# One block for the trunk step, another order behind the RG-LRU, and its gates in split fp32r matmuls

## The chip, the cores and the metric

The kernel runs on one core of a Trainium2 chip. The metric is the time of one execution on the device in microseconds. The kernel before took 1818.25 us (median of 3 runs, 1817.33 to 1819.15).

## The reference

One step of a one-layer streaming encoder in fp32, for a prompt of 1024 frames and 32 further frames of a running stream, 1056 tokens of width 1024 in all. The layer is a gated merge of two branches and then a mixture of experts:

```python
proj = xn @ w_in                                  # 1024 -> 8 * 1024: lx, lg, q, k, v, rg, ga, gb
xc = conv_b + sum(xp[:, j:j + L] * conv_w[j] for j in range(4))          # xp: lx behind 3 earlier rows
r = sigmoid(blockdiag(xc, lru_wa) + lru_ba)       # 8 blocks of 128 x 128
i = sigmoid(blockdiag(xc, lru_wx) + lru_bx)
a = exp(-8 * r * softplus(-lru_lambda)); mult = sqrt(1 - a * a)          # 1 at position 0
hs = scan(h = a * h + mult * i * xc)
y_lru = (gelu(lg) * hs) @ w_lru_o
y_ret = (silu(rg) * group_norm(retention(rope(q), rope(k), v))) @ w_ret_o
h = x + (sigmoid(ga) * y_lru + sigmoid(gb) * y_ret) @ w_out
h = h + moe(rms_norm(h))                          # top-1 of 4 groups, top-2 of its 8 SwiGLU experts
y = rms_norm(h)
```

It also returns the last conv rows, the LRU state and the retention state.

## The kernel before

**Arithmetic.** A product in which both factors are long is computed as three fp32r matmuls: each factor is split into a high half (a copy rounded to fp32r, by ScalarE, lines named `split_hi`) and a low half (the rest, a subtraction on VectorE, `split_lo`), and high x high, high x low and low x high are summed in PSUM (L248 to L250). Weights come in slices of 128 columns in two buffers (`s` = 0 and 1, `turn` counts), each slice gives a product of 3 column groups (352 tokens) x 8 k x 3 matmuls.

**Stages.** `start` (norm), `lru`, `gates` for ga, `retention`, `gates` for gb and `mixed` (output products of both branches, merged) run in one block of instruction streams; a second block holds `out_proj` and `experts`. Each stage has a program for each engine, and an engine runs the programs of the stages one after the other. Engines wait for each other on semaphores only; at the end of a block all of them meet, after SP has waited for every store (`all_stored`). The SBUF and PSUM of the first block's stages is handed to the second block's.

**lru** (L452) goes over 8 blocks n of 128 channels. TensorE computes the product of lg (buffer 1) and of lx (buffer 0) for the next block, and between its column groups the gates of block n: for each of 3 columns of xc (353 tokens) one fp32 matmul for r and one for i (L523), into two banks. VectorE evicts lx, does the convolution (`conv`), `split_lo`, `mult`, evicts lg, `split_lo`, `scan`. ScalarE does sigmoids, `split_hi`, Exp and Tanh (`decay`), Sqrt, `split_hi`, Gelu.

**gates** for ga (L698) has the same product form. The first slice's product is run by `lru`; the third slice's halves are made by `split_hi` ahead of the first Sigmoid on ScalarE, and by `split_lo` on VectorE behind the eviction of the first gate (L760), which itself stands behind the last `scan`.

**mixed** (L868) works in 8 pairs of 128-wide output blocks, with seven products per pair on quarters of the factors. In the last pair ScalarE copies the halves of weights (L1025) and three partial sums (L1202), VectorE adds, multiplies with the gate (L1244, L1247) and POOL adds the result to `merged` in DRAM (L969). SP has loaded w_out into SBUF during pair 5 (L953).

**out_proj** (L2061) goes over 9 tiles t of 128 tokens: `merged` is loaded (`load_m`, L2110), split (L2217, L2265), multiplied with w_out in two halves of 512 columns (L2170 to L2172), the residual x is loaded (`load_x`, L2119) and added (L2274), the sum turned by TensorE (L2181), and router logits computed (L2192). The halves of w_out are made at the start (L2251, L2309), and SP clears the first block's semaphores between the first loads and the load of tile 2. POOL scales the router's weights (L2148). What sets the order is the order in which the code is written: each engine's queue is strict.

## Time and profile before

| | |
|---|---|
| median of 3 runs | 1818.25 us |
| profiled execution | 1817.24 us |
| its span | 1815.5 us |
| mean granted TensorE clock | 0.984 |
| TensorE, VectorE, ScalarE, POOL busy | 96%, 68%, 49%, 12% |
| start and lru | 0 to 242 us |
| ga, retention, gb | 242 to some 890 us |
| mixed | to 1053 us |
| out_proj, first to last matmul | 1065 to 1188 us |
| experts | to the end |

The span runs from the first to the last instruction. A busy share is a mean over stages. In the table of windows further down, PEclk is the mean granted clock in that stretch as a share of 2.4 GHz; the other level is 1.2 GHz.

### The profile page before, as it was taken

To read this page: it belongs to the slowest core of one execution; us is meant where nothing else is said; L and a number is where in the kernel's file an instruction comes from. 1 tells how busy PE (TensorE), PEld (TensorE's weight loads), DVE (VectorE), ACT (ScalarE), POOL (GpSimd) and SP (SyncE) were. 2 spreads that over 40 slices of the span, in tenths; PEclk is the share of its full clock that TensorE was granted. 3 is DMA by queue.
4 is the path that set the end of the run, shared out by engine and by line. 5 is a ranking of instruction groups with operands and counts; after the bars stand their busy time and mean duration, and the time that the engine had idled before them with its cause. 6 is when DMAs were issued, how large, how long until landed. Compare 5 with 4: busy or idle time off the path is not lost. (4 is left out here: it accounts for less than half of the span.)

```text
span 1815.5 us, 26495 instructions
## 1 busy us (share of the span) xinstructions
PE 1750.6 (96%) x10261; PEld 1522.8 (84%) x10261; DVE 1230.9 (68%) x1593; ACT 882.0 (49%) x993; POOL 220.1 (12%) x146
## 2 busy tenths in 40 slices
PE   8999999999999999999999979989999999999993
PEld 6999989999999999999999968847777777777772
DVE  8777664356545556455667642458888888999886
ACT  6456552222322222223434232237887878788875
POOL 0000000000000000000000120023232332333231
PEclk9999999999999999999999989989999999999997
DMA  4111127311111111114779866458999999999994
GB/s 159 38 42 53 53 107 302 125 50 38 35 38 38 38 49 32 40 27 154 272 249 341 225 181 245 171 228 322 375 382 388 383 386 373 383 382 391 384 344 153
DMA packets 158441, 362.03 MB, mean 199 GB/s; under 512 B 12321, under 2 KB 107777, under 8 KB 131720
## 3 DMA queue, kind: packets, MB, share of 16 engines
q1 hardware_dynamic: 144648, 315.92, 47.3%
q0 software_dynamic: 12832, 31.80, 7.0%
q10 hardware_dynamic: 864, 12.98, 1.7%
q8 instruction: 65, 1.06, 0.2%
q14 instruction: 32, 0.26, 0.0%
HBM read 308.72 MB, written 61.34 MB: 204 GB/s over the span
## 5 line engine op out<-in xcount | busy, mean ns | idle before, releaser
L248 PE MATMUL job_ps<-parts,w_hi 128*128 128x352 f32 x1488 | 495.8, 333 | 6.4 <-DVE w_lo L233 4.4
L250 PE MATMUL job_ps<-parts,w_lo 128*128 128x352 f32 x1488 | 479.0, 322 | 0.0
L249 PE MATMUL job_ps<-parts,w_hi 128*128 128x352 f32 x1488 | 478.4, 321 | 0.0
L248 PEld LDWEIGHTS job_ps<-parts,w_hi 128*128 128x128 f32 x1488 | 280.3, 188 | 10.6 <-DVE w_lo L233 4.7
L249 PEld LDWEIGHTS job_ps<-parts,w_hi 128*128 128x128 f32 x1488 | 281.0, 189 | 2.6
L250 PEld LDWEIGHTS job_ps<-parts,w_lo 128*128 128x128 f32 x1488 | 280.1, 188 | 0.0
L2893 DVE TENSOR_TENSOR ex_raw_lo<-ex_raw,ex_w_hi 128x2048 fp32r<-128x2048 f32 x88 | 200.0, 2284 | 11.0 <-ACT ex_w_hi L2758 10.8
L2758 ACT ACTIVATE ex_w_hi<-ex_raw 128x2048 fp32r<-128x2048 f32 x88 | 168.8, 1918 | 51.8 <-PE ex_y L2627 23.9
L227 ACT ACTIVATE w_hi<-w_raw 128x1024 fp32r<-128x1024 f32 x62 | 65.2, 1051 | 191.5 <-PE job_ps L250 123.6
L969 POOL DMA_DIRECT2D merged<-rstd x8 | 7.1, 892 | 1018.1 <-DVE rstd L1247 1018.1
L2893 DVE TENSOR_TENSOR u_lo<-u,ex_w_hi 128x2048 fp32r<-128x2048 f32 x52 | 118.3, 2286 | 13.0 <-ACT ex_w_hi L2758 10.8
L2893 DVE TENSOR_TENSOR raw_more_lo<-raw_more,ex_w_hi 128x2048 fp32r<-128x2048 f32 x52 | 118.2, 2285 | 10.5 <-ACT ex_w_hi L2758 10.5
L2758 ACT ACTIVATE ex_w_hi<-u 128x2048 fp32r<-128x2048 f32 x52 | 99.5, 1917 | 33.5 <-PE ex_y L2627 14.7
L2758 ACT ACTIVATE ex_w_hi<-raw_more 128x2048 fp32r<-128x2048 f32 x52 | 99.5, 1917 | 30.0 <-PE ex_up L2627 12.7
L2625 PE MATMUL ex_gate<-ex_w_hi,ex_x_hi 128*96 128x512 f32 x260 | 103.9, 400 | 2.4 <-DVE ex_x_lo L2899 1.3
L2625 PE MATMUL ex_up<-ex_w_hi,ex_x_hi 128*96 128x512 f32 x260 | 104.0, 400 | 0.0
L2627 PE MATMUL ex_gate<-ex_w_hi,ex_x_lo 128*96 128x512 f32 x260 | 103.9, 400 | 0.0
L2627 PE MATMUL ex_up<-ex_w_hi,ex_x_lo 128*96 128x512 f32 x260 | 102.8, 395 | 0.0
L2625 PE MATMUL ex_y<-ex_w_hi,ex_h_hi 128*96 128x512 f32 x248 | 99.4, 401 | 0.0
L2538 POOL DMA_INDIRECT ex_rows<-xf_rows,h_row x32 | 93.3, 2914 | 38.6 <-POOL h_row L2526 22.8
L2627 PE MATMUL ex_y<-ex_w_hi,ex_h_lo 128*96 128x512 f32 x248 | 97.5, 393 | 0.0
L233 DVE TENSOR_TENSOR w_lo<-w_raw,w_hi 128x1024 fp32r<-128x1024 f32 x62 | 75.8, 1222 | 23.1 <-ACT w_hi L227 20.2
(359 smaller groups left out, 3441.8 us busy)
## 6 DMA issues: line engine op xcount, KB each, us to landing
ex_raw<-in_w_chunks SPq DMA_DIRECT2D x88, 1024.0 KB, 10.2
u<-in_w_chunks SPq DMA_DIRECT2D x52, 1024.0 KB, 9.4
raw_more<-in_w_chunks SPq DMA_DIRECT2D x52, 1024.0 KB, 9.5
w_raw<-in_w_in SPq DMA_DIRECT2D x64, 512.0 KB, 4.3
parts_lru<-lp_stage SPq DMA_DIRECT2D x4, 2112.0 KB, 9.9
gates_lru<-gate SPq DMA_DIRECT2D x8, 528.0 KB, 5.6
gates_ret<-gate SPq DMA_DIRECT2D x8, 528.0 KB, 5.8
parts_ret<-mx_parts_early SPq DMA_DIRECT2D x2, 2112.0 KB, 8.0
```

Of the source, the lines that this page charges most:

```text
L227: act.activation(M.w_hi[s][:], M.w_raw[s][:], ACT.Copy).then_inc(M.hi_done[s], 1)
L233: dve.tensor_tensor(M.w_lo[s][:], M.w_raw[s][:], M.w_hi[s][:].bitcast(F32), ALU.subtract).then_inc(M.split_done[s], 1)
L248: pe.matmul(out, M.w_hi[s][:, k, :], x_hi[:, k, cols], start=(k == 0), stop=False)
L249: pe.matmul(out, M.w_hi[s][:, k, :], x_lo[:, k, cols], start=False, stop=False)
L250: mm = pe.matmul(out, M.w_lo[s][:, k, :], x_hi[:, k, cols], start=False, stop=(k == KD - 1))
L969: pool.dma_start(merged[b][:, cols], tile[o % RING], accum_op=ALU.add).then_inc(put[o % RING], 16)
L2538: pool.indirect_dma_start(out=xe[b][0:SLOTS, :], out_offset=None, in_=xf_rows, in_offset=bass.IndirectOffsetOnAxis(ap=row[e % ROWS][:], ax ...
L2625: pe.matmul(out, a_hi, b_hi, start=first, stop=False)
L2627: return pe.matmul(out, a_lo, b_hi, start=False, stop=last)
L2758: act.activation(w_hi[n % SPLIT][:], raw[n % RAW], ACT.Copy).then_inc(hi_done, 1)
L2893: dve.tensor_tensor(w_lo[n % RAW], raw[n % RAW], w_hi[n % SPLIT][:].bitcast(F32), ALU.subtract).then_inc(lo_done, 1)
```

## The change

**Gates of the LRU.** The gate weights and xc are split into halves, and each fp32 matmul becomes three fp32r matmuls; the columns are 354, 354 and 352 wide, over a 1060th column that is filled once. ScalarE makes the high halves (`conv_hi`: for block n+1 behind `decay(n)`), VectorE the low ones (`conv_lo`: behind `split_lo(0)`, ahead of `mult`). TensorE waits for `gates_lo`.

**Behind the LRU.** On ScalarE the high half of ga's third slice comes directly behind the last sigmoids. On VectorE the eviction of ga's first gate comes ahead of the last `mult`, and the low half of the third slice behind it, ahead of the last `scan`.

**One block.** Both blocks become one, so engines no longer meet between `mixed` and `out_proj`. In the last pair of `mixed`, SP loads 6 of the 8 k slices of `merged` for tile 0, and ScalarE and VectorE make halves of w_out and of those slices; TensorE runs these 6 slices of tile 0 (both column halves) directly behind the last pair, then the other two. SP clears the semaphores only when tile 0's first half, the router's scaled weights and tile 1's halves are done. Some tensors are laid out in another order so that what is written early does not overlap what is still read. The diff, cut to its core:

```diff
         wg = sb("w_gates", [P, 2, P])
+        wg_hi, wg_lo = (sb(f"w_gates_{n}", [P, 2, P], F32R) for n in ("hi", "lo"))
+        GW = (354, 354, 352)
+        xc_hi, xc_lo = (sb(f"conv_out_{n}", [P, sum(GW)], F32R) for n in ("hi", "lo"))
         wg_in = sem("wg_in")
+        xc_edge = sem("xc_edge")
+        gates_hi, gates_lo = sem("gates_hi"), sem("gates_lo")
...
         def gates(n):
             if n:
-                sp.wait_ge(gate_done, n * (2 * CT))
+                sp.wait_ge(gates_lo, 2 * n)
             for g, name in enumerate(("lru_wa", "lru_wx")):
                 sp.dma_start(wg[:, g, :], A[name][0, n, :, :]).then_inc(wg_in, 16)
 
...
     def tensor(pe):
         def gates(n, c):
             if c == 0:
-                pe.wait_ge(wg_in, n * 32 + 32)
-                pe.wait_ge(xc_done, n + 1)
+                pe.wait_ge(gates_lo, 2 * n + 2)
+            at = slice(c * CG, c * CG + GW[c])
             for g in range(2):
                 if n or c:
                     pe.wait_ge(gate_free[g], n * CT + c)
-                pe.matmul(pg[g][:, 0:CG], wg[:, g, :], xc[n % 2][:, c * CG:(c + 1) * CG],
-                          start=True, stop=True).then_inc(gate_done, 1)
+                out = pg[g][:, 0:GW[c]]
+                pe.matmul(out, wg_hi[:, g, :], xc_hi[:, at], start=True, stop=False)
+                pe.matmul(out, wg_hi[:, g, :], xc_lo[:, at], start=False, stop=False)
+                pe.matmul(out, wg_lo[:, g, :], xc_hi[:, at], start=False, stop=True).then_inc(gate_done, 1)
 
         for n in range(KD):
             if n:
...
+                    act.activation(dst[:, c * CG:end], pg[g][:, 0:end - c * CG], ACT.Sigmoid,
                                    bias=R.par[:, n + bias:n + bias + 1]).then_inc(gate_free[g], 1)
+
+        def conv_hi(n):
+            act.wait_ge(wg_in, n * 32 + 32)
+            act.activation(wg_hi[:], wg[:], ACT.Copy).then_inc(gates_hi, 1)
+            if n == 0:
+                act.wait_ge(xc_edge, 1)
+            act.wait_ge(xc_done, n + 1)
+            act.activation(xc_hi[:, 0:XC], xc[n % 2][:], ACT.Copy).then_inc(gates_hi, 1)
 
         def decay(n):
             act.wait_ge(gate_free[0], n * CT + CT)
...
         gelu(0)
+        conv_hi(0)
         for n in range(KD):
             sigmoids(n)
+            if n == LAST:
+                p.next_rounding(act)
             if n < LAST:
                 J.split_hi(act, 0, n + 2)
             decay(n)
+            if n < LAST:
+                conv_hi(n + 1)
             act.wait_ge(m2_done, n + 1)
             act.activation(mu[:], mu[:], ACT.Sqrt).then_inc(mult_out, 1)
             if n < LAST:
...
 
+        def conv_lo(n):
+            dve.wait_ge(gates_hi, 2 * n + 1)
+            dve.tensor_tensor(wg_lo[:], wg[:], wg_hi[:].bitcast(F32), ALU.subtract).then_inc(gates_lo, 1)
+            dve.wait_ge(gates_hi, 2 * n + 2)
+            dve.tensor_tensor(xc_lo[:, 0:XC], xc[n % 2][:], xc_hi[:, 0:XC].bitcast(F32), ALU.subtract).then_inc(gates_lo, 1)
+
...
         conv(0)
+        dve.wait_ge(xc_done, 1)
+        for x in (xc_hi, xc_lo):
+            dve.tensor_copy(x[:, XC:], xc[0][:, XC - 1:XC]).then_inc(xc_edge, 1)
         J.split_lo(dve, 1, 1)
+        conv_lo(0)
         softplus(dve)
         for n in range(KD):
             if n < LAST:
...
                 conv(n + 1)
                 J.split_lo(dve, 0, n + 2)
+                conv_lo(n + 1)
+            if n == LAST:
+                p.next_eviction(dve)
             mult(n)
+            if n == LAST:
+                p.next_difference(dve)
             if n < LAST:
                 for c in range(CT):
                     gate_input(dve, n + 1, c)
...
             before.after_first_gate(act)
         for i in range(KD + (1 if following else 0)):
-            if i + 2 < len(products):
+            if i + 2 < len(products) and (before or i):
...
         for i in range(KD + (1 if following else 0)):
-            if i in gate_of and not (before and i == 0):
+            if i in gate_of and i:
                 gate_input(dve, gate_of[i])
             if i not in gate_of:
                 p.first_values(dve)
-            if i + 2 < len(products):
+            if i + 2 < len(products) and (before or i):
                 J.split_lo(dve, *products[i + 2][0])
             if i in gate_of:
...
     p.first_gate = lambda dve: gate_input(dve, 0)
+    p.third_hi = lambda act: J.split_hi(act, *products[2][0])
+    p.third_lo = lambda dve: J.split_lo(dve, *products[2][0])
     p.stored = lambda eng: (eng.wait_ge(stored[0], 16 * KD // 2), eng.wait_ge(stored[1], 16 * KD // 2))
     p.stored_first = lambda eng: (eng.wait_ge(stored[0], 16), eng.wait_ge(stored[1], 16))
...
             for i in range(4):
                 o = 4 * p + i
+                if p == PAIRS - 1 and i == 3:
+                    for b in range(RING):
+                        sp.wait_ge(stored[b], 16 * KEPT // RING)
+                        sp.wait_ge(put[b], 16 * (KEPT // RING - 1))
+                    sp.wait_ge(x_done[1], 3 * p + 2)
+                    prog.out_proj.early_load(sp)
                 if i == 2 and p + 2 < PAIRS:
...
                 load_part(act, 3)
+            if p == PAIRS - 1:
+                act.wait_ge(z_done[1], 2 * p + 1)
+                prog.out_proj.weights_hi(act, range(0, 3))
             keep_x(p, 2, ra)
+            if p == PAIRS - 1:
+                prog.out_proj.weights_hi(act, range(3, 4))
+                prog.out_proj.early_hi(act)
+                prog.out_proj.weights_hi(act, range(4, KD - 1))
+                act.wait_ge(y_done[1], 2 * p + 2)
+                prog.out_proj.weights_hi(act, range(KD - 1, KD))
             if leaving:
                 load_part(act, 4)
                 lru_hi(act, 2)
...
                 weights_sums(dve, p + 1)
+            if p == PAIRS - 1:
+                prog.out_proj.weights_lo(dve, range(0, 2))
             out(p, 1, Z, z_done, 1, z_out, ra, 3)
+            if p == PAIRS - 1:
+                prog.out_proj.weights_lo(dve, range(2, 3))
+                prog.out_proj.early_lo(dve)
             if p + 1 < PAIRS:
                 weights_lo(dve, p + 1, 0)
             out(p, 2, Y, y_done, 2, y_out, ra, 3)
...
                 weights_lo(dve, p + 1, 1)
+            if p == PAIRS - 1:
+                dve.wait_ge(y_done[1], 2 * p + 2)
+                prog.out_proj.weights_lo(dve, range(3, 4))
             out(p, 3, Z, z_done, 2, z_out, rb, 2)
 
-    p = Programs(sync, gpsimd, tensor, scalar, vector)
...
+    def bank_free(pe, half):
+
+        if half == 0:
+            pe.wait_ge(copied[1], 3 * PAIRS)
+        else:
+            pe.wait_ge(y_out[0], 2 * PAIRS)
+
+    prog = p = Programs(sync, gpsimd, tensor, scalar, vector)
+    p.bank_free = bank_free
...
         w_hi = sb("w_hi", [P, KD, D], F32R)
-        w_lo = sb("w_lo", [P, KD, D], F32R)
+        w_lo_at = sb("w_lo", [P, KD, D], F32R)
+        w_lo = [w_lo_at[:, (5, 6, 7, 4, 0, 1, 2, 3)[k], :] for k in range(KD)]
...
 
-        load_m(0)
+        sp.dma_start(m_raw[0][:, KE:, :], m_view[:, KE:, span(0)]).then_inc(m_in[0], 16)
         load_m(1)
         for t in range(XR):
             load_x(t)
         sp.dma_start(H.const[:], A["const_small"]).then_inc(H.const_in, 16)
+        sp.wait_ge(out_done[0], 1)
+        sp.wait_ge(rt_scaled, 1)
+        sp.wait_ge(m_hi_done, 2)
+        sp.wait_ge(m_lo_done, 2)
         for s in R.spent:
             sp.sem_clear(s)
         sp.sem_inc(R.cleared, 1)
...
 
-        for t in range(NTILE + 1):
+        def first_tile():
+            out = [po[half][:, :] for half in range(2)]
+            pe.wait_ge(m_early_lo, 1)
+            for half in range(2):
+                p.bank_free(pe, half)
+                for k in range(KE):
+                    if half == 0:
+                        pe.wait_ge(w_lo_done, k + 1)
+                    at = slice(half * 512, half * 512 + 512)
+                    pe.matmul(out[half], m_hi[0][:, k, :], w_hi[:, k, at], start=(k == 0), stop=False)
+                    pe.matmul(out[half], m_hi[0][:, k, :], w_lo[k][:, at], start=False, stop=False)
+                    pe.matmul(out[half], m_lo[0][:, k, :], w_hi[:, k, at], start=False, stop=False)
+            pe.wait_ge(m_lo_done, 1)
+            pe.wait_ge(w_lo_done, KD)
+            for half in range(2):
+                at = slice(half * 512, half * 512 + 512)
+                for k in range(KE, KD):
+                    pe.matmul(out[half], m_hi[0][:, k, :], w_hi[:, k, at], start=False, stop=False)
+                    pe.matmul(out[half], m_hi[0][:, k, :], w_lo[k][:, at], start=False, stop=False)
+                    mm = pe.matmul(out[half], m_lo[0][:, k, :], w_hi[:, k, at], start=False, stop=(k == KD - 1))
+                mm.then_inc(out_done[half], 1)
+
+        first_tile()
+        for t in range(1, NTILE + 1):
             if t < NTILE:
                 project(t, 0)
             if t == 1:
...
             act.wait_ge(m_in[b], 16 * (t // 2) + 16)
+            if t == 0:
+                act.activation(m_hi[b][:, KE:, :], m_raw[b][:, KE:, :], ACT.Copy).then_inc(m_hi_done, 1)
+                return
             if t >= 2:
...
 
-        def weights(ks):
-            for k in ks:
-                dve.wait_ge(w_hi_done, k + 1)
-                dve.tensor_tensor(w_lo[:, k, :], w_raw[k], w_hi[:, k, :].bitcast(F32),
-                                  ALU.subtract).then_inc(w_lo_done, 1)
-
+        weights_lo(dve, range(4, KD))
+        split(0)
         dve.memset(H.logits[:], 0.0).then_inc(init, 1)
-        weights(range(0, 3))
-        split(0)
-        weights(range(3, KD))
         dve.wait_ge(rt_in, 80)
...
 
+    def weights_hi(act, ks):
+
+        act.wait_ge(R.w_out_in, 16 * KD)
+        for k in ks:
+            act.activation(w_hi[:, k, :], w_raw[k], ACT.Copy).then_inc(w_hi_done, 1)
+
+    def weights_lo(dve, ks):
+
+        for k in ks:
+            dve.wait_ge(w_hi_done, k + 1)
+            dve.tensor_tensor(w_lo[k], w_raw[k], w_hi[:, k, :].bitcast(F32), ALU.subtract).then_inc(w_lo_done, 1)
+
+    def early_load(sp):
+
+        sp.dma_start(m_raw[0][:, 0:KE, :], merged.rearrange("k p t -> p k t")[:, 0:KE, span(0)]).then_inc(m_early_in, 16)
+
+    def early_hi(act):
+
+        act.wait_ge(m_early_in, 16)
+        act.activation(m_hi[0][:, 0:KE, :], m_raw[0][:, 0:KE, :], ACT.Copy).then_inc(m_early_hi, 1)
+
+    def early_lo(dve):
+
+        dve.wait_ge(m_early_hi, 1)
+        dve.tensor_tensor(m_lo[0][:, 0:KE, :], m_raw[0][:, 0:KE, :], m_hi[0][:, 0:KE, :].bitcast(F32),
+                          ALU.subtract).then_inc(m_early_lo, 1)
+
     p = Programs(sync, gpsimd, tensor, scalar, vector)
+    p.weights_hi, p.weights_lo, p.early_load, p.early_hi, p.early_lo = weights_hi, weights_lo, early_load, early_hi, early_lo
     p.projected = lambda eng: eng.wait_ge(out_done[1], NTILE)
...
```

In the place of the two blocks, one block runs for each engine the programs of `stages`, on SP then `all_stored`, and then those of `out_proj` and `experts`; `ru.next_rounding`, `ru.next_eviction` and `ru.next_difference` are `ga.third_hi`, `ga.first_gate` and `ga.third_lo`. `bank_free` waits until the PSUM bank that tile 0 is summed in has been read by the last pair.

## Rows read from the trace of the kernel before

**Rows 1.** The page's busy times: us, share of the span, instructions.
```profile
PE 1750.6 (96%) x10261; PEld 1522.8 (84%) x10261; DVE 1230.9 (68%) x1593; ACT 882.0 (49%) x993; POOL 220.1 (12%) x146
```
**Rows 2.** TensorE's waits: who waited for whom, us in total, times, longest.
```profile
PE op_out L2170 <- DVE op_m_lo L2265: 12.7, 1, 12.7
PE job_ps L248 <- DVE w_lo L233: 4.4, 1, 4.4
```
**Rows 3.** Timeline, TensorE, 230 to 236 us: start, duration, engine, line, operation.
```profile
230.62 1.35 PE L523 MATMUL lru_pg<-conv_out,w_gates 128*128 128x353 f32 x4
231.96 0.33 PE L249 MATMUL job_ps<-parts,w_hi 128*128 128x352 f32 x1
...
235.63 1.35 PE L523 MATMUL lru_pg<-conv_out,w_gates 128*128 128x353 f32 x4
```
**Rows 4.** Timeline of a steady block of the LRU, 129 to 160 us.
```profile
134.88 0.49 DVE L590 TENSOR_TENSOR conv_in<-job_ps,rstd 128x320 f32<-128x320 f32 x1 [4.53 <-PE job_ps L250]
139.97 1.16 ACT L553 ACTIVATE tanh_la<-r_gate,lam_pos 128x1059 f32<-128x1059 f32 x1
141.60 1.25 DVE L649 TENSOR_TENSOR mult<-decay_a 128x1059 f32<-128x1059 f32 x1
151.15 1.35 PE L523 MATMUL lru_pg<-conv_out,w_gates 128*128 128x353 f32 x4
```
**Rows 5.** Timeline of the LRU's first block, 40 to 75 us.
```profile
46.34 1.22 DVE L233 TENSOR_TENSOR w_lo<-w_raw,w_hi 128x1024 fp32r<-128x1024 f32 x1
48.88 1.35 PE L523 MATMUL lru_pg<-conv_out,w_gates 128*128 128x353 f32 x4
```
**Rows 6.** Timeline behind the LRU, 240 to 285 us; brackets: idle before, released by.
```profile
248.91 1.09 ACT L564 ACTIVATE mult<-mult 128x1059 f32<-128x1059 f32 x1 [1.43 <-DVE mult L652]
257.88 0.66 PE L248 MATMUL job_ps<-parts,w_hi 128*128 128x352 f32 x1 [4.38 <-DVE w_lo L233]
271.88 1.06 ACT L227 ACTIVATE w_hi<-w_raw 128x1024 fp32r<-128x1024 f32 x1 [8.51 <-PE job_ps L250]
```
**Rows 7.** Windows: busy us of PE, PEld, DVE, ACT, POOL; granted clock; DMA share, GB/s.
```profile
258.00:264.00 6.00, 6.00 (x25) 6.00 (x26) 4.71 (x6) 5.25 (x6) 0.00 (x0) 0.64 0.68 213
...
1066.00:1072.00 6.00, 6.00 (x17) 4.60 (x17) 6.00 (x6) 3.90 (x5) 2.12 (x1) 0.56 0.99 322
```
**Rows 8.** Timeline around the blocks' meeting, 1024 to 1110 us, by engine.
```profile
1044.17 0.63 ACT L1025 ACTIVATE w_hi<-w_raw 128x512 fp32r<-128x512 f32 x1 [2.54 <-PE job_ps L1135]
1059.78 2.95 ACT L2251 ACTIVATE op_w_hi<-u 128x1024 fp32r<-128x1024 f32 x3 [12.30 <-DVE h_logits L2312]
...
1053.43 0.43 DVE L1247 TENSOR_TENSOR gate<-gate 128x264 f32<-128x264 f32 x1
...
1054.16 0.86 POOL L969 DMA_DIRECT2D merged<-gate  x1 [2.07 <-DVE gate L1247]
1069.88 2.96 POOL L2148 TENSOR_TENSOR op_w_router<-op_w_router,par 128x288 f32<-128x288 f32 x1 [6.61 <-DMA h_bias<-in_b_router_expert]
...
1059.28 1.00 SPq L2110 DMA_DIRECT2D op_m_raw<-merged  x2
1062.27 0.76 SPq L2125 DMA_DIRECT2D h_const<-in_const_small  x1
1068.11 0.38 SPq L2110 DMA_DIRECT2D op_m_raw<-merged  x1
```
**Rows 9.** From issue to landing: stores into merged, loads of merged, loads of x.
```profile
DMA to landing us min/median/max: 4.1/4.1/4.2
DMA to landing us min/median/max: 3.8/7.3/8.4
DMA to landing us min/median/max: 9.6/9.8/10.5
```
**Rows 10.** Timeline, TensorE, the output projection's first matmuls of tiles 0 and 2.
```profile
1065.55 0.80 PE L2170 MATMUL op_out<-op_w_hi,op_m_hi 128*128 128x512 f32 x1 [12.68 <-DVE op_m_lo L2265]
...
1092.74 0.48 PE L2170 MATMUL op_out<-op_w_hi,op_m_hi 128*128 128x512 f32 x1
```

## The prediction before the run

> **What bounds the kernel now.** I read the busy times first, then what TensorE waited for, then the timeline around the edits. TensorE is busy for 96% of the span [rows 1], so time is gained only by giving it less work or by closing a gap in its row. Its waits name the two gaps that this change touches: 12.7 us ahead of the output projection (L2170) and 4.4 us ahead of a gate product (L248) [rows 2]. Behind each gap the granted clock is at its lower level for a while (mean 0.64 and 0.56 of 2.4 GHz) [rows 7], so a gap costs more than its length. The profiled execution took 1817.24 us, 1.0 below the median of the runs, 1818.25; the sum goes against the former and I add 1.0 at the end.
>
> **The gates' matmuls.** A column of the big product is 24 fp32r matmuls. From the second of them (231.96) to the next pair of gate matmuls (235.63) there are 23 steps, so one takes 3.67/23 = 0.160 us. From the pair's start (230.62) to that second matmul 1.34 us pass; less the 0.16 of the first, a pair (two fp32 matmuls, recorded as four) costs 1.18 [rows 3]. The change makes it six fp32r matmuls of at most 354 columns: 6 x 0.160 x 354/352 = 0.97. No row shows this width, but the nearest is the 352-column product itself; at worst the pair stays at 1.18, at best 6 x 354/2400 = 0.885 (one column a cycle). I take 0.97: 24 pairs (8 blocks, 3 columns) x 0.21 gives **5.2 us less** (0 to 7.1).
>
> By the row, one fp32 matmul takes 1.18/2 = 0.59, four times 353/2400. The Trainium skill (FP8 and Floating Point Precision, TensorE Precision Notes) says that true FP32 takes four passes, and the row agrees; by passes alone, three for four, the saving would be 24 x 0.295 = 7.1. The product's own rows stay short of a column a cycle, so the term stays at 5.2.
>
> What feeds these matmuls grows: per block ScalarE copies the gate weights (128x256) and conv_out (128x1059), VectorE subtracts both. By the nearest rows that is 0.4 + 1.09 [rows 6] and 0.4 + 1.25 [rows 4]. In a steady block ScalarE ends the tanh at 141.1, so the copies end at 142.6. VectorE is free of split_lo at 141.6, so xc_lo is ready at about 143.9; mult began at 141.6 before. TensorE asks for it at 151.15: 7 us of cover [rows 4]. What is queued behind the waiting conv_lo on VectorE (mult, gate_input, split_lo, scan) moves by 1 to 2.3 us, and VectorE waited 4.5 us for the last column of the next block in any case [rows 4]. Cost: nothing; with that cover gone, each us late would be paid up to 8 times. Only the first block has none: conv(0) ends at 46.3; two one-column copies (0.1 each, 0.4 at most), split_lo(1,1) (1.22) and the two subtractions (1.65) end at 49.4, where TensorE asked at 48.7 [rows 5]. **0.65 us more** (0.3 to 1.5). softplus, queued behind, is needed only by decay(0), behind three more columns.
>
> **VectorE's order behind the LRU.** TensorE waits from 253.5 to 257.88 for w_lo of the third gate product, which VectorE writes behind the scan and an eviction; ScalarE's half of it stood behind the Sqrt [rows 6]. After the change ScalarE makes that half (1.06) ahead of decay(7), which moves decay, mult and Sqrt by as much: mult's end from 248.9 to 249.95 [rows 6]. VectorE evicts the first gate while it waits for decay anyway, and subtracts from 249.95 to 251.2, under the Sqrt. Needed at 253.5: 2 us of cover. What is late next is the scan, by 1 us, and behind it the next product's eviction and split, 2.6 us of work due 11.5 after 253.5. The wait goes, and so does the slow clock behind it: the product that began at 257.88 was over when ScalarE went on at 271.88 [rows 6], 18.4 after the one before, where 72 x 0.160 = 11.5 is its full rate. **6.85 us less** (4.4 to 6.9).
>
> **The transition.** Before: VectorE's last multiply ends at 1053.86, its accumulating store goes out at 1054.16 [rows 8] and lands 4.2 later [rows 9], the block ends, SP loads from 1059.28, the halves of w_out and merged follow, and TensorE starts at 1065.55 after 12.68 idle: it stopped at 1052.87. Tile 2 starts at 1092.74 [rows 10]; the gain is measured there.
>
> After, in the last pair: ScalarE from 1044.17 (0.63, then) three halves of w_out (2.95 by the row of three, to 1047.8), two copies of x (0.4 each, to 1048.5), a half, 6/8 of tile 0 (0.8, to 1050.3), four more halves (to 1054.2) [rows 8]. VectorE, free at 1045.5: two halves (1.22 each, to 1048.3), out 1 (four times 0.43, to 1050.0), a half and 6/8 of tile 0 (to 1052.1), out 2 (to 1053.8), a half (to 1055.0), out 3 to 1056.6: **its last multiply comes 2.7 us later**, and with it the last store. TensorE is not held in the pair: out 1 frees the second bank at 1049.8, needed by the last 12 matmuls (0.120 each) at 1051.4. From 1052.9 it has the 36 matmuls of 6/8 of tile 0 (0.160 x 512/352 = 0.232 each, 8.4); it waits some 2 us for VectorE's fifth half (1057.8) and is through at 1064.
>
> The rest hangs on the last store: out at 1056.9, landed at 1061.1. No block ends, so the 0.9 from landing to load goes. SP sends the last 2/8 of tile 0 (128 KB; 0.9 to 3.8 us by the 512 KB rows, I take 3), tile 1, three of x. Tile 0 is through at 1067.9. Tile 1 landed 8.4 and x 9.6 us after its issue [rows 9] with 512 KB ahead; with 128 KB ahead I take 1.2 off (3.8 is the most): 1068.8 and 1070.4. Splitting tile 1 (1.06 + 1.22) and the first half of tile 0's residual add (0.7), queued behind it on VectorE, end at 1071.8: TensorE idles another 4 us. Two routes then lead to tile 2.
> (i) TensorE: 48 matmuls (11.1), the turns and the logits. Before, 96 matmuls, these and the slow clock took 1092.74 - 1065.55 = 27.2 [rows 10]; 22.3 are the matmuls at full rate, some 2.6 the slow clock (5.7 us at half rate, by the 0.56 [rows 7]), which leaves 2.3. So 1071.8 + 13.4 = 1085.2, up to 1087.8 if the clock falls again.
> (ii) SP: the clearing of semaphores now waits for tile 1's halves (1071.1) and for POOL's router product, which ended at 1072.8 [rows 8] and moves with the issue of its loads, 2 us, to 1070.8. The clears took from 1063.0 to 1068.1 [rows 8]: 5.1. Tile 2's load goes out at 1076.2, lands 7.3 later (the median; 3.8 to 8.4 [rows 9]), is copied by ScalarE (1.06) ahead of its two copies of tile 0's turned rows (1.1), for which the logits (1.5) wait: tile 2 at 1087.2.
> I take (ii), the later: 1092.74 - 1087.2 = **5.5 us less** (0 to 15). Tile 3's load follows at 1077 and is needed at 1100, so it is covered.
>
> Sum: -5.2 + 0.65 - 6.85 - 5.5 = -16.9: 1800.3 against the profiled execution, **1801.3** beside the median. All behind it is bound by TensorE and moves along.
>
> **Rivals.**
> 1. The slow clock lasts. TensorE works in short stretches between 1055 and 1072; if it stays at 1.2 GHz (512/1200 = 0.427 a matmul) until tile 1's first half is over, tile 0 ends at 1073.3, that half at 1083.6, and tile 2 starts at 1091.5. The transition gives 1.2: 1805.6. For it: the clock was low behind a wait of 4.4 us [rows 2, 7]. Against it: the short waits here are about 2, 1 and 4, and TensorE runs for 4 us between them. The Trainium skill (TensorE: Matmul & The Clock Gate, A second HAM failure mode: psum-queue depth-cycling) describes short idles between groups of matmuls that bring the clock down again and again, which speaks for this rival; no row of before shows such a pattern.
> 2. The wait only moves: tile 2's load or x is 5 us later than I have it. Transition nothing: 1807. For it: five loads share the queue, and x landed up to 10.5 after its issue [rows 9]; against it: less stands ahead of them than before.
> 3. The transition closes: loads land near 3.8 and TensorE runs on from 1052.87: tile 2 at 1052.87 + 27.2 - 2.6 = 1077.5, 15.2 gained: 1791.6. Against it: route (ii) has 5.1 of clears that no load shortens.
> 4. The gates gain nothing (a pair stays at 1.18 for what no row shows): 1806.5.
> 5. Slower: conv_lo becomes the bound of the LRU. It waits on ScalarE behind decay, and holds mult, split_lo and the scan. If the gates had to wait d for it in all 8 blocks, 8d is paid; from d = 2.1 the whole gain is gone, at d = 3 the time is 1825. It must come 9 us later than worked out, three times what the four added instructions of a block take together, so little speaks for it.
>
> **How the numbers follow.** Forecast 0.56 (own range 1797 to 1804), rival 1 0.12, 2 0.08, 3 0.10, 4 0.05, 5 0.09, half of which stops within 0.2% of before. The range, 1794 to 1808, leaves out rivals 3 and 5, 19 in 100. A change under 0.2% (3.6 us) can't be told from none here. So faster 0.91, same 0.045, slower 0.045.
>
> **What would show it.** Gates: column starts 0.2 us closer in 24 places, and one wait of 0.6 ahead of the first pair; a wait in each block is rival 5. Behind the LRU: no wait ahead of the third gate product, and the full clock from 250 to 270. Transition: in place of the 12.7 us, waits of about 2, 1 and 4, the last for h_done behind x or tile 1; SP's load of tile 2 some 5 us behind tile 1's halves. I am wrong if the time is outside 1794 to 1808, and right for the wrong reason if the transition closes while the gates' pairs stay as they are.

## The result, and the profile after

The changed kernel takes **1805.41 us** (median of 4 runs, 1803.11 to 1805.57) where the kernel before takes 1817.79 (4 runs): a ratio of 0.9931, 95% interval 0.9916 to 0.9945. That is 12.4 us less, where 16.9 were forecast. The profiled execution after took 1805.57, its span is 1803.8 (before 1815.5).

TensorE's busy time and its waits after (who waited for whom, us in total, times, longest), from the page and the view of waits:

```profile
PE 1747.5 (97%) x10309; PEld 1528.1 (85%) x10309; DVE 1242.0 (69%) x1612; ACT 890.9 (49%) x1010; POOL 216.1 (12%) x146
...
PE job_ps L1175 <- DVE w_lo L1084: 4.8, 2, 2.8
PE op_out L2286 <- DVE op_m_lo L2358: 3.5, 1, 3.5
PE op_out L2278 <- DVE op_w_lo L2425: 1.8, 2, 1.7
PE lru_pg L529 <- ACT r_gate L551: 1.5, 1, 1.5
PE job_ps L1175 <- issue: 1.0, 1, 1.0
PE lru_pg L529 <- DVE conv_out_lo L668: 0.2, 1, 0.2
```

Both waits of [rows 2] are gone: nothing stands ahead of a gate product any more, and 12.7 us ahead of the output projection became 1.8 + 3.5. But two waits are new (r_gate 1.5, issue 1.0), and that for w_lo in the mixed stage grew from 2.2 (0.9 and 1.3) to 4.8.

To place the gain, I compare the start of the same instruction in both timelines. After (ScalarE behind the third gate product and at the end of the mixed stage, TensorE at tile 2):

```profile
262.61 1.06 ACT L227 ACTIVATE w_hi<-w_raw 128x1024 fp32r<-128x1024 f32 x1 [3.22 <-issue]
...
1039.86 0.63 ACT L1069 ACTIVATE w_hi<-w_raw 128x512 fp32r<-128x512 f32 x1 [2.54 <-PE job_ps L1179]
...
1082.04 0.48 PE L2244 MATMUL op_out<-op_w_hi,op_m_hi 128*128 128x512 f32 x1
```

Against 271.88 [rows 6], 1044.17 [rows 8] and 1092.74 [rows 10] this gives, with one more pair at the end of gb's products (828.96 and 819.09):

| stretch | us after less before | forecast |
|---|---|---|
| start, LRU, to the third gate product | -9.3 | -11.4 |
| ga, retention, gb | -0.6 | 0 |
| mixed | **+5.6** | 0 |
| transition, to tile 2 | -6.4 | -5.5 |
| the rest, to the span's end | -1.0 | 0 |
| sum | -11.7 | -16.9 |

The surprise is the mixed stage: nothing in it was changed before its last pair, and it gives back over half of what was gained ahead of it.

**The LRU.** TensorE's row of the pair that stood in [rows 3], after:

```profile
228.81 0.32 PE L529 MATMUL lru_pg<-conv_out_hi,w_gates_hi 128*128 128x354 f32 x1
...
229.79 0.32 PE L248 MATMUL job_ps<-parts,w_hi 128*128 128x352 f32 x1
```

A pair takes 0.98 where it took 1.18. The third block, after, by VectorE, ScalarE and TensorE:

```profile
92.77 1.26 DVE L668 TENSOR_TENSOR conv_out_lo<-conv_out,conv_out_hi 128x1059 fp32r<-128x1059 f32 x1 [0.55 <-ACT conv_out_hi L560]
93.94 1.25 DVE L676 TENSOR_TENSOR mult<-decay_a 128x1059 f32<-128x1059 f32 x1
...
97.70 1.09 ACT L585 ACTIVATE mult<-mult 128x1059 f32<-128x1059 f32 x1 [3.66 <-DVE mult L679]
103.45 0.56 ACT L551 ACTIVATE r_gate<-lru_pg,par 128x354 f32<-128x354 f32 x1
...
104.06 0.43 PE L529 MATMUL lru_pg<-conv_out_hi,w_gates_hi 128*128 128x354 f32 x1 [1.46 <-ACT r_gate L551]
```

and before, ScalarE and TensorE:

```profile
94.70 1.09 ACT L564 ACTIVATE mult<-mult 128x1059 f32<-128x1059 f32 x1 [1.42 <-DVE mult L652]
100.45 0.56 ACT L543 ACTIVATE r_gate<-lru_pg,par 128x353 f32<-128x353 f32 x1
...
103.16 1.35 PE L523 MATMUL lru_pg<-conv_out,w_gates 128*128 128x353 f32 x4
```

VectorE's mult now stands behind conv_lo, so ScalarE's Sqrt (L585) comes 3.0 later, and with it the gelu, two table loads and the next block's first sigmoid, which frees the PSUM bank for the second column. Before, that sigmoid ended 2.2 ahead of TensorE's need; now it ends 1.4 behind it. The other blocks keep some slack.

Behind the LRU the windows (columns as in [rows 7]) show the full clock where it was 0.64, and the low level around the transition:

```profile
253.00:264.00 11.00, 11.00 (x71) 11.00 (x70) 9.70 (x9) 6.15 (x6) 0.00 (x0) 1.00 0.59 220
...
1062.00:1069.00 7.00, 6.24 (x15) 4.89 (x16) 3.27 (x5) 1.30 (x2) 0.12 (x1) 0.51 0.70 268
```

**The transition**, after, by engine (the counterparts of [rows 8, 10]), and from issue to landing of tile 0's last two eighths and of x:

```profile
1052.13 0.85 POOL L1013 DMA_DIRECT2D merged<-gate  x1 [1.91 <-DVE gate L1300]
...
1071.03 0.38 SPq L2182 DMA_DIRECT2D op_m_raw<-merged  x1
...
1061.83 0.42 ACT L2313 ACTIVATE op_m_hi<-op_m_raw 128x256 fp32r<-128x256 f32 x1 [12.47 <-DMA op_m_raw<-merged]
1075.29 1.06 ACT L2317 ACTIVATE op_m_hi<-op_m_raw 128x1024 fp32r<-128x1024 f32 x1 [3.52 <-DMA op_m_raw<-merged]
...
1053.03 0.50 PE L2278 MATMUL op_out<-op_w_hi,op_m_hi 128*128 128x512 f32 x1 [1.69 <-DVE op_w_lo L2425]
1062.76 0.79 PE L2286 MATMUL op_out<-op_w_hi,op_m_hi 128*128 128x512 f32 x1 [3.54 <-DVE op_m_lo L2358]
...
op_m_raw<-merged SPq DMA_DIRECT2D x1, 128.0 KB, 5.5
op_h_tile<-in_x_prompt SPq DMA_DIRECT2D x3, 512.0 KB, 7.7
```

**The mixed stage.** TensorE's waits in it, after:

```profile
879.05 0.39 PE L1175 MATMUL job_ps<-mx_parts_early,w_hi 128*128 128x264 f32 x1 [2.84 <-DVE w_lo L1084]
898.30 0.37 PE L1175 MATMUL job_ps<-parts,w_hi 128*128 128x264 f32 x1 [0.97 <-issue]
976.56 0.39 PE L1175 MATMUL job_ps<-parts,w_hi 128*128 128x264 f32 x1 [1.95 <-DVE w_lo L1084]
...
976.00:981.00 5.00, 4.44 (x24) 4.44 (x24) 5.00 (x6) 0.39 (x1) 0.80 (x1) 0.66 1.03 300
```

(the last line is of the view of windows, columns as in [rows 7]) and before:

```profile
886.98 0.39 PE L1131 MATMUL job_ps<-mx_parts_early,w_hi 128*128 128x264 f32 x1 [0.88 <-DVE w_lo L1040]
982.50 0.39 PE L1131 MATMUL job_ps<-parts,w_hi 128*128 128x264 f32 x1 [1.31 <-DVE w_lo L1040]
```

2.0 + 1.0 + 0.6 us more waiting, and 3.4 us at the lower clock behind the last of them (1.7 by half the rate) make 5.3 of the 5.6.

The chain behind the first wait leads back to a store: w_lo waits for ScalarE, which waits for the first early part's store to land (parts_ret, 2112 KB). ScalarE sits idle for it 7.83 us before and 9.80 after:

```profile
861.93 1.97 ACT L990 ACTIVATE mx_parts_early<-u 128x2112 fp32r<-128x2112 f32 x1 [7.83 <-DMA parts_ret<-mx_parts_early]
...
854.01 1.97 ACT L1034 ACTIVATE mx_parts_early<-u 128x2112 fp32r<-128x2112 f32 x1 [9.80 <-DMA parts_ret<-mx_parts_early]
```

The view of DMA transfers over that store, before and after (queue: packets, MB, share; then the issue, KB, median us to landing):

```profile
q1 hardware_dynamic: 288, 2.70, 83.0%
...
parts_ret<-mx_parts_early SPq DMA_DIRECT2D x1, 2112.0 KB, 7.4
```

```profile
q1 hardware_dynamic: 288, 2.70, 67.5%
q8 instruction: 1, 0.02, 0.6%
...
parts_ret<-mx_parts_early SPq DMA_DIRECT2D x1, 2112.0 KB, 9.4
```

One packet of the instruction queue lies in the store after the change, and none before. The packets of this queue follow each other every 257 TensorE instructions on average, before and after alike (but for some 365 us ahead of 790, of which the traces hold none), so it carries TensorE's code. The packets of the trace after, at the store's end (start, ns, queue, bytes; data packets of the other engines and 13 writes like those shown are left out):

```
850.54 1025  hardware_dynamic 16896
...
851.51    9  hardware_dynamic     4
...
851.56  961  instruction      16384
...
851.67    9  hardware_dynamic     4
852.51  995  hardware_dynamic 16896
853.50    9  hardware_dynamic     4
```

Fifteen of the sixteen DMA engines post their last 4 bytes by 851.67. The sixteenth takes the 16 KB of code first, then its last data packet (0.995 us, where a data packet of this store takes 0.63 elsewhere), and posts at 853.50: the store lands 2 us late for one packet on one engine. The trace does not name the engines; that these packets share one is read from the times, as each starts when the one ahead of it ends. So the start of the code packet, 6.94 us after the store's issue, need not be the time at which it was asked for: the data packet ahead of it is slow already (1.025 us). The Trainium skill (DMA: Bandwidth & Descriptors, Why a DMA increments its semaphore by 16 and not by 1) says that the engines of one DMA finish independently and that only the full count means that all data has landed; these packets agree. The Trainium skill (Runtime: NRT & Kernel Launch, Instruction fetch mechanics) says that an engine's instructions are refilled in blocks of 16 KiB, 256 instructions, over a DMA queue of their own, and that the cost is mostly hidden. The size agrees for this queue (16384 bytes; a second instruction queue in the trace moves 8192 at a time). Hidden from the fetching engine it may be, but here another transfer pays 2 us.

That made a theory, **D**: the gates' part makes TensorE's code longer (six fp32r matmuls a pair for two fp32: 95 instructions of 64 bytes ahead of the mixed stage), so a code packet falls into a store that it missed before. Rivals: **B**, chance of one execution; **C**, the one block or its layout; **E**, the gates' own tiles or work.

### The profile page after: what moved, and what is told of

Same layout as the page of the kernel before. It is cut to its first block, busy times and chain, and to the rows that moved or that the text cites. A ratio compares the mean times of both kernels' runs of the same rounds, so it can differ in the third digit from the quotient of the medians.

```text
span 1803.8 us, 26627 instructions
## 1 busy us (share of the span) xinstructions
PE 1747.5 (97%) x10309; PEld 1528.1 (85%) x10309; DVE 1242.0 (69%) x1612; ACT 890.9 (49%) x1010; POOL 216.1 (12%) x146
## 4 chain that ended last, share of the span: by engine, by line
PE 87%; DVE 4%; DMA 4%; ACT 2%; issue 2%; SPq 0%; POOL 0%; POOLq 0%; ACTq 0%; DVEq 0%
PE job_ps L248 12%; PE job_ps L250 12%; PE job_ps L249 12%; PE ex_gate L2742 3%; PE ex_gate L2744 3%; PE ex_gate L2743 3%; PE ex_up L2744 3%; PE ex_up L2743 3%; PE ex_up L2742 3%; PE ex_y L2742 3%; PE ex_y L2744 3%; PE ex_y L2743 3%; PE job_ps L1175 2%; PE job_ps L1179 2%; PE job_ps L1177 2%; PE op_out L2244 2%
## 5 line engine op out<-in xcount | busy, mean ns | idle before, releaser
L3010 DVE TENSOR_TENSOR ex_raw_lo<-ex_raw,ex_w_hi 128x2048 fp32r<-128x2048 f32 x88 | 200.0, 2284 | 10.8 <-ACT ex_w_hi L2875 10.7
L3010 DVE TENSOR_TENSOR u_lo<-u,ex_w_hi 128x2048 fp32r<-128x2048 f32 x52 | 118.3, 2286 | 11.4 <-ACT ex_w_hi L2875 9.1
L3010 DVE TENSOR_TENSOR raw_more_lo<-raw_more,ex_w_hi 128x2048 fp32r<-128x2048 f32 x52 | 118.2, 2285 | 10.5 <-ACT ex_w_hi L2875 10.3
L2875 ACT ACTIVATE ex_w_hi<-raw_more 128x2048 fp32r<-128x2048 f32 x52 | 99.6, 1917 | 30.1 <-PE ex_up L2744 12.4
## 6 DMA issues: line engine op xcount, KB each, us to landing
ex_raw<-in_w_chunks SPq DMA_DIRECT2D x88, 1024.0 KB, 10.5
```

The source lines that it names most:

```text
L2875: act.activation(w_hi[n % SPLIT][:], raw[n % RAW], ACT.Copy).then_inc(hi_done, 1)
L3010: dve.tensor_tensor(w_lo[n % RAW], raw[n % RAW], w_hi[n % SPLIT][:].bitcast(F32), ALU.subtract).then_inc(lo_done, 1)
```

## The experiments

**1 to 4. What recurs, and which part brings it.** Four kernels on one chip, 16 runs of the kernel before beside them (1817.81). after_again is the changed kernel as it is. gates_alone puts the new LRU into the kernel before; gates_and_order adds the new order behind it; no_gates is the changed kernel with the old gates:

```diff
 # gates_alone: the kernel before, with the diff's lru() less its three p.next_* calls
-                pe.matmul(pg[g][:, 0:CG], wg[:, g, :], xc[n % 2][:, c * CG:(c + 1) * CG],
+                pe.matmul(out, wg_hi[:, g, :], xc_hi[:, at], start=True, stop=False)
...
 # gates_and_order: gates_alone, and
+            ru.next_rounding, ru.next_eviction, ru.next_difference = ga.third_hi, ga.first_gate, ga.third_lo
...
 # no_gates: the changed kernel, with
-                pe.matmul(out, wg_hi[:, g, :], xc_hi[:, at], start=True, stop=False)
+                pe.matmul(pg[g][:, 0:CG], wg[:, g, :], xc[n % 2][:, c * CG:(c + 1) * CG],
...
```

> The changed kernel once more, nothing edited. Theory A (the missing gain is lost in fixed places of the schedule: 1.5 us where TensorE waits for r_gate in the third block of the LRU, 2 us more at the first product of the mixed stage, some 1 to 2 at the pairs' later waits): 1805.4 again, and all these waits are in the new trace with their sizes to 0.3 us. Rival B (they are chance: one landing, one hiccup of the instruction stream, one fall of the clock): the wait of 1.5 stays, as it follows from the order of ScalarE, but the waits of the mixed stage are near 0.9 and 1.3 as before the change, and some runs are 2 to 4 us shorter than 1805.4.

> The kernel before with the gates' part alone (three fp32r matmuls, conv_hi and conv_lo); two blocks, the old order behind the LRU. By the trace of after the gates give 24 x 0.20 less, the first block costs 0.3, and the wait for r_gate in the third block 1.5: 3.0 us less at the LRU's end. Theory A: the wait of 4.4 behind the LRU and that of 12.7 in front of the output projection stay, and 1817.8 - 3.0 = 1814.8 comes out, or up to 1816.7 if the mixed stage's first product takes back 2. Rival (the new order of VectorE in the LRU loses more elsewhere): 1817 or more.

> The gates' part and the new order behind the LRU, but the two blocks and the old transition. Forecast terms: 3.0 and 6.85 less, 1807.9. Theory A: the loss in the mixed stage hangs on the work ahead of it being earlier while the transfers of the early parts are not, so it comes here too: 1810 to 1812, with a wait of over 2 us ahead of the first product of the mixed stage. Rival C (the loss comes from the one block or its layout of SBUF): no such wait, 1808.

> The changed kernel with the old fp32 gates (two matmuls a pair, no conv_hi and conv_lo); the order behind the LRU and the transition stay. If the gates are worth their 3.0 us to the end of the program: 1805.4 + 3.0 = 1808.4. If the mixed stage takes back what comes earlier (theory A at its full size): 1806 to 1807. If the gates cost as much as they give: 1805.4 or less.

Measured: after_again 1803.84 (0.9926, 0.9912 to 0.9939), gates_alone 1817.00 (0.9995, 0.9985 to 1.0004), gates_and_order 1811.70 (0.9971, 0.9959 to 0.9983), no_gates 1804.40 (0.9928, 0.9914 to 0.9941). So at the end of the program the new gates are worth nothing that can be measured: the changed kernel without them is as fast, the last of the three outcomes that its expectation named; and gates_alone came out above the 1814.8 to 1816.7 expected of it. The traces say where their 3 us go. The table gives, as above, the start of a like ScalarE instruction less that of before, at five places of before's time; "store" is the landing of the first early part, "packet" the start of the instruction packet after the store's issue, "wait" that of the mixed stage's first product:

| kernel | 306 | 819 | 1040 | 1107 | 1791 | store | packet | wait |
|---|---|---|---|---|---|---|---|---|
| before | 0 | 0 | 0 | 0 | 0 | 7.4 | 10.7 | 0.88 |
| after | -9.3 | -9.7 | -4.3 | -10.7 | -12.5 | 9.4 | 6.9 | 2.84 |
| after_again | -8.0 | -8.4 | -4.2 | -12.4 | -11.4 | 9.4 | 6.9 | 2.82 |
| after_third | -8.2 | -8.6 | -3.0 | -11.1 | -11.2 | 9.4 | 6.9 | 2.79 |
| gates_alone | -2.7 | -2.7 | +2.7 | +2.3 | +1.4 | 9.4 | 6.9 | 2.81 |
| gates_and_order | -9.8 | -9.8 | -6.3 | -5.8 | -9.3 | 9.4 | 6.9 | 2.81 |
| no_gates | -4.7 | -5.1 | -5.0 | -12.8 | -15.0 | 7.4 | 10.5 | 0.86 |
| fewer_waits | -9.7 | -10.1 | -6.7 | -14.3 | -13.7 | 7.4 | 8.2 | 0.87 |
| conv_lo_behind_mult | -11.1 | -11.5 | -8.1 | -16.2 | -16.1 | 9.4 | 6.9 | 2.81 |
| fillers | -9.9 | -10.3 | -6.7 | -14.7 | -18.1 | 9.4 | 6.9 | 2.83 |
| all_three | -11.2 | -11.5 | -9.8 | -18.1 | -18.2 | 7.4 | 8.0 | 0.86 |
| all_three_again | -11.5 | -11.7 | -10.2 | -18.4 | -20.0 | 7.4 | 8.0 | 0.87 |
| before_longer_code | -0.2 | -0.2 | +3.2 | +3.2 | +0.1 | 9.4 | 6.9 | 2.80 |
| gates_fewer_waits | -2.4 | -2.4 | +1.5 | +1.6 | +1.4 | 7.4 | 7.5 | 0.86 |

B falls: the wait of 2.8 and the landing of 9.4 recur in every trace with the new gates. C falls: gates_alone has neither the one block nor the new layout. The mixed stage (from 819 to 1040) costs no_gates nothing, and 3.4 to 5.6 in the five traces of kernels with the new gates and no other edit. Its trace has the old wait:

```profile
881.76 0.39 PE L1145 MATMUL job_ps<-mx_parts_early,w_hi 128*128 128x264 f32 x1 [0.86 <-DVE w_lo L1054]
```

The expectations' "8.6 to 8.7" is a misreading of mine: that is the shortest of several landings; the store in question goes from 7.4 to 9.4, as the table has it.

**5. fewer_waits: the code's place alone.** The second and third column of a product no longer wait again for what the first has waited for, and no order is changed. The trace has 109 TensorE instructions less, 104 of them ahead of the store, and not the 73 of the expectations: the code ahead of the store is now 9 instructions shorter than in the kernel before.

```diff
-            pe.wait_ge(M.split_done[s], turn + 1)
+            if c == 0:
+                pe.wait_ge(M.split_done[s], turn + 1)
```

> The changed kernel with nothing left out but waits that are met already: a product's second and third column no longer wait again for the halves of its weights. That takes 73 instructions of 64 bytes out of TensorE's code ahead of the mixed stage and changes no order. Theory D (in the four kernels with the new gates a 16 KB packet of the instruction queue starts 6.9 us after the store of the first early part, while the store is under way, and holds one of the 16 DMA engines: the store lands after 8.6 to 8.7 us in place of 7.4; the longer code of the gates only moved the packet there): the packet moves by 73 x 0.08 = 5.7 us to some 12.6 behind the store's start, the store lands in 7.4 again, the wait at the mixed stage's first product is 0.9 in place of 2.8, and the time is 1.9 to 4 us shorter than that of the changed kernel. Rival E (the gates' part delays the store through something else: SBUF addresses, semaphores, the time at which the stage begins): wait 2.8, landing 8.6, same time.

Measured: 1802.30 (0.9920, 0.9906 to 0.9933). The store's transfers and the mixed stage's first product in its trace:

```profile
q1 hardware_dynamic: 288, 2.70, 83.1%
...
parts_ret<-mx_parts_early SPq DMA_DIRECT2D x1, 2112.0 KB, 7.4
...
876.82 0.39 PE L1176 MATMUL job_ps<-mx_parts_early,w_hi 128*128 128x264 f32 x1 [0.87 <-DVE w_lo L1085]
```

The packet is out of the store, the store lands in 7.4, the wait is the old one: D, and E falls, since the gates are all there. The packet starts 1.3 us later, not 5.7. But in the eight late stores it starts 6.94 us after the issue every time, just as a slow data packet ends, so it seems to take its turn on that engine, and the two starts do not tell how far the request moved. With nearly the length of before's code the packet is at 8.2 and not at 10.7. When a packet is asked for is not known. The 1.0 of "issue" and the wait at 976 stayed, so only 2.0 of the 5.6 came back.

**6. conv_lo_behind_mult.** The low halves of conv_out behind mult on VectorE:

```diff
-                conv_lo(n + 1)
             if n == LAST:
                 p.next_eviction(dve)
             mult(n)
+            if n < LAST:
+                conv_lo(n + 1)
```

> The changed kernel with conv_lo(n+1) behind mult(n) on VectorE instead of ahead of it. If the wait of 1.46 us for r_gate in the third block comes from mult standing behind conv_lo, and with it ScalarE's Sqrt, gelu and the next block's first sigmoid: the wait goes, conv_out's low half is ready 3.7 us later and still in time (asked for at 97.6, ready at 96.3), and the LRU ends 1.5 us earlier; the store of the early part still lands late, so of these 1.5 us most should be kept, 1804 to 1804.5. If the low half now comes late in the blocks: a wait on conv_out_lo in each block and up to 8 x 1 us more.

Measured: 1801.69 (0.9918, 0.9904 to 0.9931). ScalarE's Sqrt and sigmoid and TensorE's second column in the third block:

```profile
94.08 1.09 ACT L585 ACTIVATE mult<-mult 128x1059 f32<-128x1059 f32 x1
...
99.83 0.56 ACT L551 ACTIVATE r_gate<-lru_pg,par 128x354 f32<-128x354 f32 x1
...
102.33 0.32 PE L529 MATMUL lru_pg<-conv_out_hi,w_gates_hi 128*128 128x354 f32 x1
```

The wait is gone. The time is lower than the 1804 to 1804.5 expected, and no kernel without the edit ran beside it to say by how much. At 306 the three traces with this edit stand at -11.1, -11.2 and -11.5, the six with gates and order and without it at -8.0 to -9.9. The cause of the 1.46 is shown.

**7. fillers.** 14 matmuls of 512 columns, whose result nobody reads, in the wait ahead of tile 0's last two eighths:

```diff
+            p.fill_free(pe)      # until the bank that they write has been read
+            for _ in range(14):
+                pe.matmul(pt[0][:], m_hi[0][:, 0, :], w_hi[:, 0, 0:512], start=True, stop=True)
             pe.wait_ge(m_lo_done, 1)
```

> The changed kernel with 14 matmuls of 512 columns, whose result nobody reads, in the 3.5 us in which TensorE waits for the last two eighths of tile 0. If the idle time is what takes the clock to its lower level behind it (1062 to 1069 in the profile of after): it stays at the full rate, tile 2 starts some 2.7 us earlier and so does everything behind it: 1802.5. If tile 2's load is what holds tile 2 (the route that the prediction took): nothing at the end, 1805. If the clock falls all the same: 1805.

Measured: 1802.12 (0.9920, 0.9906 to 0.9933). TensorE there:

```profile
1056.71 3.33 PE L2284 MATMUL op_turned<-op_w_hi,op_m_hi 128*128 128x512 f32 x14
1060.47 0.50 PE L2290 MATMUL op_out<-op_w_hi,op_m_hi 128*128 128x512 f32 x1 [0.42 <-DVE op_m_lo L2362]
1064.44 0.47 PE L2245 MATMUL op_out<-op_w_hi,op_m_hi 128*128 128x512 f32 x1 [0.92 <-DVE op_h_tile L2374]
```

The clock stays at 2.4 GHz through the transition, here and in the two traces of all_three, so the idle time is what lowers it. But the transition (1040 to 1107) is 8.0 us shorter than before, no more than in traces of kernels without fillers where the low stretch was 3.4 us (after_again 8.2, conv_lo_behind_mult 8.1, no_gates 7.9). Most of what the clock gives shows again as a wait of 0.9 for VectorE's residual add, and the 2.7 us expected at tile 2 do not come. Only after's low stretch of 6.8 was worse (6.4).

**8. all_three.** Edits 5 to 7 together:

> The three edits together: fewer waits, conv_lo behind mult, the fillers. If they are separate losses: 1.9 to 4, 1.5 and 2.7 less, 1797 to 1799.5 where the changed kernel takes 1804 to 1805.5. If the code's place spoils another transfer, one of the gains is missing, and the trace names the transfer.

Measured: 1801.69 (0.9917, 0.9903 to 0.9931). The trace has the gains up to tile 2 (-18.1, against -10.7 to -12.4 of the unedited kernel), but the runs are not faster than with one edit, and miss the 1797 to 1799.5 expected. The changed kernel without an edit did not run beside these four (before there: 1817.39, 9 runs), and their intervals overlap with its own, so what one edit is worth at the end is not told.

**9 to 12. The code's place in the kernel before, and a direct comparison.** before_longer_code is the kernel before with waits that are met already between the matmuls of a product, 96 instructions. The counter of 24 pairs starts anew in each of four stages, so they do not all lie in the LRU's first product, as its expectation says: the trace has 24 instructions more at 41 to 44 us, at 239 to 243, at 337 to 341 and at 801 to 805, all ahead of the store. gates_fewer_waits is gates_alone with edit 5; after_third and all_three_again stand beside each other on one chip (before there: 1817.58, 23 runs).

```diff
             pe.matmul(out, M.w_hi[s][:, k, :], x_hi[:, k, cols], start=(k == 0), stop=False)
+            self.pad(pe, M.split_done[s], turn + 1)      # 24 times in each of four stages: the wait twice
```

> The kernel before, with nothing changed but 24 pairs of waits that are met already, put between the matmuls of the LRU's first product: 96 more instructions (6144 bytes) of TensorE code ahead of the mixed stage, where the new gates add 95. Theory D (the place of the code decides): the 16 KB instruction packet falls into the store of the first early part as it does with the new gates; the store lands in 8.6 in place of 7.4, the wait at the mixed stage's first product is 2.8 in place of 0.88, and the kernel is 2 to 4 us slower than before, besides what the 96 instructions take in the LRU themselves (0 to 5 us by the 0.05 us that such a wait shows). Rival E (the delay comes from the gates' tiles or work): wait 0.88, landing 7.4.

> The kernel before with the gates' part alone, as in gates_alone, and without the 73 waits that are met already: TensorE's code ahead of the mixed stage is 22 instructions longer than before, not 95. Theory D: the gates now keep about 2 of their 3 us, 1814.5 to 1815.5 where gates_alone took 1817.0; wait 0.9 at the mixed stage's first product. Rival E: 1817.

> The changed kernel once more, beside the next one on the same chip, so that the two can be compared directly: 1803.5 to 1805.5, the waits of 1.46 and 2.8 as in its other two traces.

> The three edits again, beside the changed kernel on the same chip. If the gains that the traces show up to tile 2 (1.4 in the LRU, 2.0 at the first store, up to 1.7 of clock in the transition) reach the end: 2 to 4 us less than the run before this one. If the clock behind the router takes them back by chance: within 1 us of it.

Measured: before_longer_code 1818.44 (1.0009, 0.9998 to 1.0020); gates_fewer_waits 1815.75 (0.9990, 0.9981 to 0.9998); after_third 1805.52 (1802.54 to 1806.81; 0.9931, 0.9917 to 0.9945); all_three_again 1801.47 (1798.01 to 1803.25; 0.9915, 0.9901 to 0.9928). The kernel before with nothing but longer code:

```profile
q1 hardware_dynamic: 288, 2.70, 67.3%
q8 instruction: 1, 0.02, 0.6%
...
parts_ret<-mx_parts_early SPq DMA_DIRECT2D x1, 2112.0 KB, 9.4
...
888.54 0.39 PE L1142 MATMUL job_ps<-mx_parts_early,w_hi 128*128 128x264 f32 x1 [2.80 <-DVE w_lo L1051]
```

The picture of the late store, without the gates: packet 6.9 after the issue, landing 9.4, wait 2.80, and 3.4 us lost in the mixed stage (1.9 by the wait, the rest by a stretch at the lower clock behind it and by the later w_lo). The mechanism is shown from both sides. Its price at the end is not: the median is 0.9 above before, where 2 to 4 were expected, with an interval that holds no change. gates_fewer_waits, with the gates and the store in time, has an interval just below 1, 1.8 us under before; but it did not run beside gates_alone, and their intervals overlap. The traces show why. Between 1186 and 1260 the shift against the one trace of before jumps: from +3.2 to 0.0 in before_longer_code, from -14.7 to -18.0 in fillers, and in the three traces of the same changed kernel by -1.8, +0.7 and -0.1, so it is chance. There the first experts wait for their gathered rows (ex_rows) 1.0 to 4.7 us, in three traces of the same changed kernel 1.3, 4.7 and 3.1, and the clock is at its lower level for 10 to 17 us in all. The three edits together beat the changed kernel by 4.0 us on the same chip; five of their six runs lie below the fastest run of after_third, while the intervals of the two ratios to before overlap from 0.9917 to 0.9928.

## Why the prediction was right, and where not

**Gates' matmuls: held.** 0.97 forecast, 0.98 measured a pair: 24 x 0.20 = 4.8 us less. **First block: held, a little high.** The first pair starts 0.78 later, of which 0.42 are the start of this execution: 0.36 for the forecast 0.65, with a wait of 0.23.

**"Cost: nothing" of what is queued behind conv_lo: failed in one block of eight.** The steady block came out as worked out (conv_out_lo ready at 143.64 for 143.9, asked for at 151.15). I followed the queue of VectorE to mult and the scan and stopped at "VectorE waited 4.5 us in any case"; the chain goes on from mult over ScalarE's Sqrt, gelu and sigmoid to TensorE's bank. That costs 1.46 us in the third block.

**Behind the LRU: held.** The split row moved by 9.27, of which 2.28 are there at the last pair of gates (240.68 and 238.40) and 0.2 that pair: 6.8 for the forecast 6.85, clock 1.00 from 253 to 264.

**Transition: near the forecast in this trace (6.4 for 5.5), by another route.** SP's side held: with the 4.3 us added that this execution was ahead at the last pair, POOL's last store goes out at 1056.4 (1056.9 forecast) and tile 2's load at 1075.3 (1076.2). Three sizes missed. Tile 0's last two eighths took 5.5 us, beyond my bound of 3.8, with the loads for the router, tile 1 and x in flight beside them: the wait ahead of them is 3.54, not 1. x landed in 7.7, not 8.4 (9.6 less 1.2), and the wait of 4 us for h_done did not come. Tile 2's load was in ScalarE's hands 4.3 after its issue, not 7.3, so route (ii) ended ahead of route (i), and TensorE's route set tile 2, with 6.8 us at the lower clock, as in rival 1 but shorter. That 6.4 is near 5.5 is luck. In the eight later traces of kernels with this transition the low stretch is 3.4 us or none, and it gives 7.6 to 8.3: the term was 2.1 to 2.8 too small.

**"All behind it is bound by TensorE and moves along": the step that failed.** It was not worked out, and it is false at the mixed stage's first product: the view that [rows 2] is taken from was read for the two waits that the change touches, and the wait of 0.88 at that product, a sign that this stage hangs on a store's landing, was passed over. The stage gave back 5.6 us, 2.0 of them by the code packet in that store, about 1.0 by a wait that the profile puts down to nothing, the rest at the later w_lo and the clock behind it. So the time landed inside 1794 to 1808, but above the 1797 to 1804 of the forecast itself: the wide range took in losses that I did not foresee, and the transition stood against them with 0.9 more than forecast (up to 2.8 in later traces). Rival 4 (the gates gain nothing) came true at the end of the program, though not as it was written: the matmuls are faster and another stage takes it back.

What stays open: the 1.0 us of "issue" (898.30) is a row of 0.9 to 1.2 in nine traces of kernels whose TensorE code was made longer or shorter, and in neither before nor no_gates. In conv_lo_behind_mult, fillers and before_longer_code, where 3.4 us at the lower clock stand behind the first wait, the shift steps at that place by 0.2 or less. An 8 KB instruction packet starts within 0.3 us of the wait's begin in eight of the nine, but not in gates_alone, so its cause is not settled. The wait at 976 grows to 1.4 to 2.5; whether code packets do that too was not tried.

## What to carry to other kernels

Read the waits that a change does not touch: a stage that starts with a wait, even 0.9 us, is fed by something other than the bounding engine, and time gained ahead of it can be lost there. When a change alters the number of instructions, compare the landings of the critical transfers and look for packets of the instruction queue inside them; taking out waits that are met already moves them and changes no order, though by how much can't be told from the count. When work is put ahead of a step on one engine, follow that step's result through every engine until it reaches the bounding one, in the early blocks too.

## What the runs showed of the hardware that was not expected

- A 16 KB instruction packet on one of 16 DMA engines delays a 2112 KB store from 7.4 to 9.4 us when it starts 6.9 us after the store's issue, between the last data packets of that engine, and not at all when it starts at 7.5 us or later, when the last writes of the store have been posted (by 7.1). It is the same to 0.1 us in eight traces against six.
- 96 more instructions that only wait for what is met already cost TensorE nothing that shows where they stand, 24 each at four places: the shift is +0.3 at 28 us and at 60, +0.3 at 235 and at 252, -0.2 at 335 and at 342, and -0.2 at 799 and at 807.
- TensorE's clock fell to 1.2 GHz around the idle times of 1.7 and 2.0 to 3.7 us ahead of tile 0's parts: for 6.8 us in one trace with this transition, for 3.4 in five, and not at all in the three where the second idle time was filled.
